# The first four tiles through the input projection together, and the sample tile in tenth place

### What does this kernel compute?

```
mod = (silu(c) @ w_ada + b_ada)                       # w_ada 1024 x 6144
sh1, sc1, g1, sh2, sc2, g2 = split(mod, 6)
h = rmsnorm(x, norm1_g) * (1 + sc1) + sh1
q, k, v, gz, r, bg, cg, hin = split(h @ w_in)          # w_in 1024 x 3088
logd = log_sigmoid(gz @ w_gate_up + b_gate) / 16
o, state = gla_recurrence(q, k, v, logd, state)        # 4 heads
o = rmsnorm(o, gla_norm_g) * silu(r)
u = cg * hin
yc = bg * (w0*u[t-2] + w1*u[t-1] + w2*u[t])            # 512 channels
x = x + g1 * (concat(o, yc) @ w_out)
h = rmsnorm(x, norm2_g) * (1 + sc2) + sh2
x = x + g2 * (square(relu(h @ w_up)) @ w_down)         # width 4096
y = rmsnorm(x, final_g)
```

### What does the change do?

The tiles 0 to 3 are projected together: their normed and transposed activations stand side by side as 512 columns, and each group of w_in is applied to all four when it has landed (bgz, v, bqk, r, bH, bC, bB). Gate, scan, convolution and the products of these tiles work on 512 columns too; attention and state stay one tile after the other. The loads of w_in come in the order vg, qk, r, H, C, B. The output projections of the first five tiles are moved into the stages of tiles 5 and 6. The scale's blocks of w_ada come ahead of the shift's; the transposed tiles 0 and 1 are modulated on VectorE, 2 and 3 on ScalarE. There are two more buffers for x in the first pass, which share memory with the four tiles' activations, so that the loads of tiles 5 and 6 wait for the last B group; the load of tile 4 waits for vg. The sample tile goes from place 6 to place 9, and blocks of w_ada and w_up are loaded at other stages. The diff, cut to its core:

```diff
-SPOS = 6
+NB = 4
+
+SPOS = 9
 LAG = 3
 NBLK = 9
 NU = NBLK * NE
 
...
+VECS = (1, 0, 2, 4, 3, 5)
...
+ADA_SLOT = (0, 1, 2, 0, 1, 2, 1, 2, 0, 1, 2, 0)
+MOD_AT = {6: 6, 7: 7, 8: 9, 9: 8, 10: 10, 12: 11}
...
+
+def late_outs(k):
+
+    return {5: (0, 1, None), 6: (2, 3, 4)}.get(k, (k - 2 if k > 6 else None, None, None))
+
+
 def pe_order():
 
-    for j in range(4):
-        yield "mod", j
+    yield "mod", 0
     yield "T", 0
-    for k in range(NT):
+    yield "mod", 1
+    yield "T", 1
+    yield "mod", 2
+    yield "T", 2
+    yield "T", 3
+    yield "mod", 3
+    yield "bgz", 0
+    yield "v", 0
+    yield "bgu", 0
+    yield "bgu", 1
+    for j in (1, 2, 3):
+        yield "v", j
+    for m in range(4):
+        yield "bqk", m
+    yield "r", 0
+    yield "r", 1
+    yield "att", 0
+    yield "r", 2
+    yield "r", 3
+    yield "bH", 0
+    yield "o", 0
+    yield "kv", 0
+    for c in (1, 2, 3):
+        yield "bH", c
+    yield "att", 1
+    yield "oT", 0
+    yield "T", 4
+    yield "bC", 0
+    yield "o", 1
+    yield "kv", 1
+    for c in (1, 2, 3):
+        yield "bC", c
+    yield "att", 2
+    yield "oT", 1
+    for k in range(NB, NT):
+        head, mid, end = late_outs(k)
         yield "gz", k
         yield "H", k
-        if k >= 2:
-            yield "out", k - 2
-        if k >= 1:
+        if head is not None:
+            yield "out", head
+        if k > NB:
             yield "att", k - 1
-        yield "C", k
+            yield "C", k
         yield "gu", k
         yield "v", k
-        if k == 1:
+        if k == NB:
+            yield "o", 2
+            yield "kv", 2
+            for c in range(3):
+                yield "bB", c
+            yield "att", 3
+            yield "oT", 2
+            yield "bB", 3
+            yield "C", k
             yield "mod", 4
-        if k >= 1:
-            yield "o", k - 1
-            yield "kv", k - 1
-        if k == 1:
+        yield "o", k - 1
+        yield "kv", k - 1
+        if mid is not None:
+            yield "out", mid
+        if k == NB:
             yield "mod", 5
             yield "sel", (4, 0)
         if k == LAST:
             yield "T", NT
         yield "r", k
-        if k == 1:
+        if k == NB:
             yield "sel", (4, 1)
-        if 4 <= k <= 9:
-            yield "mod", k + 2
+        if k in MOD_AT:
+            yield "mod", MOD_AT[k]
         yield "T", (k + 1 if k < LAST else NT + 1)
-        if k == 1:
+        if k == NB:
             yield "sel", (5, 0)
+        if end is not None:
+            yield "out", end
         yield "B", k
-        if k == 1:
+        if k == NB:
             yield "sel", (5, 1)
         yield "qk", k
-        if k >= 1:
-            yield "oT", k - 1
+        yield "oT", k - 1
...
+                elif what == "bgz":
+                    b = take((what, i))
+                    pe.wait_ge(in_vg, 16)
+                    for t in range(NB):
+                        emptied(("T", t))
+                    group(b, pb[b][0:16, :], lambda kc: w_vg[:, kc, 512:528], lambda kc: hTb[:, kc, :], 8)
+                elif what == "bgu":
+                    b = take((what, i))
+                    emptied(("bgz", 0))
+                    pe.matmul(pb[b][:, :], lhsT=wg_sb[0:16, i * 128:(i + 1) * 128], rhs=gzb, start=True, stop=True).then_inc(full[b], 1)
+                elif what in ("bqk", "bH", "bC", "bB"):
+                    w, arrived = {"bqk": (w_qk, in_qk), "bH": (w_H, in_H), "bC": (w_C, in_C), "bB": (w_B, in_B)}[what]
+                    pe.wait_ge(arrived, 16)
+                    b = take((what, i))
+                    group(b, pb[b][:, :], lambda kc: w[:, kc, i * 128:(i + 1) * 128], lambda kc: hTb[:, kc, :], 8)
...
-            yield "sq", 0
-            yield "sq", 1
-            for k in range(NT):
-                if k >= 2:
+            for n in range(4):
+                yield "sq", n
+            yield "bT", 2
+            yield "bT", 3
+            yield "sq", 4
+            yield "bgz", 0
+            yield "v", 0
+            yield "bgu", 0
+            yield "v", 1
+            yield "bln", 0
+            yield "v", 2
+            yield "beq", 0
+            yield "v", 3
+            yield "r", 0
+            yield "r", 1
+            yield "kT", 0
+            yield "r", 2
+            yield "r", 3
+            yield "bH", 0
+            yield "bH", 1
+            yield "o", 0
+            yield "bH", 2
+            yield "bH", 3
+            yield "kT", 1
+            yield "oT", 0
+            yield "o", 1
+            yield "kT", 2
+            yield "oT", 1
...
+                if k == NB:
+                    yield "o", 2
+                    yield "kT", 3
+                    yield "sq", 5
+                    yield "oT", 2
...
+                elif what == "bC":
+                    filled((what, i))
+                    emptied(("bH", i))
+                    b = U[what, i][0]
+                    dve.tensor_tensor(out=u_b4[:, i, :], in0=pb[b][:, :], in1=z_b4[:, i, :], op=ALU.mult).then_inc(free[b], 1)
...
                     pool.dma_start(out=wmix[:, 0:4224], in_=w_vgd).then_inc(in_vg, 16)
+                    pool.dma_start(out=mix_chunk[4], in_=w_qkd).then_inc(in_qk, 16)
+                    pool.dma_start(out=mix_chunk[2], in_=w_rd).then_inc(in_r, 16)
                     pool.dma_start(out=mix_chunk[0], in_=w_Hd).then_inc(in_H, 16)
                     pool.dma_start(out=mix_chunk[1], in_=w_Cd).then_inc(in_C, 16)
-                    pool.dma_start(out=mix_chunk[2], in_=w_rd).then_inc(in_r, 16)
                     pool.dma_start(out=mix_chunk[3], in_=w_Bd).then_inc(in_B, 16)
-                    pool.dma_start(out=mix_chunk[4], in_=w_qkd).then_inc(in_qk, 16)
...
-                s = n % NX
-                if n >= NX:
-                    sp.wait_ge(out_x[s], 16 * (n // NX))
+                s = x_slot(n)
+                if s >= NX:
+
+                    filled(("bB", 3))
...
-            for n in range(1, NX):
+            for n in range(1, NB):
                 load_x(n)
+            sp.wait_ge(in_vg, 16)
+            load_x(NB)
+            load_x(5)
+            load_x(6)
...
-            for k in range(2, NT + 1):
-                store_x1(k - 2)
-                load_x(k + 3)
+            for k in range(5, NT + 1):
+                for j in late_outs(k) if k < NT else (LAST - 1,):
+                    if j is not None:
+                        store_x1(j)
+                        if j < 5 or j >= 7:
...
+
+                    pool.wait_ge(out_x[5], 16)
+                    pool.wait_ge(out_x[6], 16)
                     for q in range(2):
-                        pool.memset(qmz[q], 0.0).then_inc(cleared, 1)
+                        pool.memset(qmz[q], 0.0).then_inc(qm_clear, 1)
+                elif what == "tap":
+                    emptied(("bC", i))
+                    pool.tensor_tensor(out=z_b4[:, i, :], in0=u_b4[:, i, :], in1=V(wc[:, 2, i:i + 1], [[0, 512]]), op=ALU.mult).then_inc(tap_c, 1)
```

More of the change, by code:

```diff
@@ L176, in bank_uses @@
     for what, i in pe_order():
-        if what == "T":
+        if what in ("bgz", "bgu", "bqk", "bH", "bC", "bB") or (what in ("v", "r") and i < NB):
+            use((what, i), FIRST[ring_first[0] % 5])
+            ring_first[0] += 1
+        elif what == "mod" and i < 4:
+            use(("mod", i), (0, 2, 3, 0)[i])
+        elif what == "T" and i < NB:
+            use(("T", i), 4 + i)
+        elif what == "T":
             bank = 7 if i != NT else 2
@@ L284, in build_program @@
         fg_row = fgv[:, :]
-        xr = [sb(f"xr{i}", [128, D]) for i in range(NX)]
+        xr5 = [sb(f"xr{i}", [128, D]) for i in range(NX)]
         xn = [sb(f"xn{i}", [128, D], BF16) for i in range(2)]
@@ L312, in build_program @@
         rl = [er[:, :], u_p[:, :, :].rearrange("p c t -> p (c t)")[:, 0:512]]
+        xr = [t[:, :] for t in xr5] + [h2x[:, i, :] for i in range(2)]
+        hTb = h2b.rearrange("p (k t) -> p k t", k=8)
+        f3, f4, f5 = [pre_chunk[i].bitcast(F32) for i in (3, 4, 5)]
+        z_b4, u_b4 = [a.rearrange("p (c t) -> p c t", c=4) for a in (f3, f4)]
+        elb, cumb, ekb = f3[:, 0:1024], f3[:, 1024:2048], f4[:, 0:1024]
+        mixTb = pre_chunk[0].rearrange("p (c t) -> p c t", c=8)
+        eqb = late[:, 0:1024]
+        v_b4 = late[:, 1024:2048].bitcast(BF16)
+        qinb = [tmpG[:, 512 * i:512 * (i + 1)].bitcast(BF16).rearrange("p (c t) -> p c t", c=2) for i in range(2)]
+        kinb = G[1][:, 0:512].bitcast(BF16).rearrange("p (c t) -> p c t", c=2)
+        gzb = er[0:16, :]
         ss = sb("ss", [128, 6])
@@ L372, in h_dst, with v_of, sr_of, er_of @@
             return h2T[(j // 2) % 2][:, kc, (j % 2) * 128:(j % 2 + 1) * 128]
+        def v_of(i):
+            return v_b4[:, 512 * i:512 * (i + 1)] if i < NB else v_bf[i % 2]
+        def sr_of(i):
+            return f5[:, 512 * i:512 * (i + 1)] if i < NB else sr[i % 2]
+        def er_of(i):
+            return flat(hin) if i < NB and i % 2 else er[:, :]
```

(121 more changed lines are left out.)

332 lines of the change are left out of this document (211 added, 121 removed).

### What does the profiler show before the change?

One profiled execution on the slowest core, in us unless ns is written; L12 is line 12 of the kernel. 1 busy time (PEld: TensorE's weight loads), 2 busy tenths in 40 slices (PEclk: granted clock), 3 DMA queues, 4 the chain that ended last, 5 costly groups with the idle time before them and its releaser, 6 DMA issues.

```text
span 919.7 us, 19944 instructions; the slowest of 8 cores (912.5 to 919.7 us)
## 1 busy us (share of the span) xinstructions
PE 828.0 (90%) x7386; PEld 575.9 (63%) x7386; DVE 367.5 (40%) x747; ACT 305.0 (33%) x798; POOL 258.2 (28%) x282
## 2 busy tenths in 40 slices
PE   0157799998999999997999999999999999999995
PEld 0145377766667777674466666666666666666663
DVE  0013245546546555562144325253242533435132
ACT  2003254563255456532222223232232322322121
POOL 4112245665566566462002003020010201002021
PEclk9999799999899999998899999999999999999998
DMA  9999418543386381169950202002020010201010
GB/s 174 195 170 170 77 47 213 137 112 93 70 209 137 79 184 66 48 137 189 173 127 1 92 1 93 1 24 70 1 92 1 28 66 1 92 1 47 1 43 29
DMA packets 16983, 80.28 MB, mean 87 GB/s; under 512 B 2020, under 2 KB 2804, under 8 KB 12152
## 3 DMA queue, kind: packets, MB, share of 16 engines
q0 software_dynamic: 5184, 37.78, 24.0%
q1 hardware_dynamic: 11704, 41.21, 13.6%
HBM read 96.65 MB, written 20.12 MB: 127 GB/s over the span
## 4 chain that ended last, share of the span: by engine, by line
PE 86%; DMA 6%; issue 2%; DVE 2%; ACT 2%; POOL 1%; another core or an unknown queue 1%; POOLq 0%; ACTq 0%; DVEq 0%
PE pb L396 53%; PE pb L561 26%; DMA wmix<-w_in_C 4%; DMA wpre<-w_ada 2%; PE pb L424 2%; PE pb L430 1%; PE pb L456 1%; DVE h2T L880 0%; PE pb L475 0%; PE pb L494 0%; PE pb L522 0%; PE pb L488 0%; PE pb L504 0%; PE pb L490 0%
## 5 line engine op out<-in xcount | busy, mean ns | idle before, releaser
L396 PE MATMUL pb<-hT,wmix 128*128 128x128 bf16 (+1 forms) x2312 | 147.9, 226 | 19.6 <-DMA wmix<-w_in_H 5.6
L1209 POOL TENSOR_TENSOR xr<-xr,tmpG 128x512 f32<-128x512 f32 x34 | 42.1, 1266 | 429.7 <-DVE tmpG L1001 429.7
L396 PEld LDWEIGHTS pb<-hT,wmix 128*128 128x128 bf16 (+1 forms) x2312 | 138.1, 101 | 27.2 <-issue 23.9
L396 PE MATMUL pb<-h2T,wpre 128*128 128x256 bf16 (+1 forms) x1152 | 126.5, 269 | 0.1
L396 PE MATMUL pb<-h2T,wmix 128*128 128x256 bf16 (+1 forms) x1152 | 124.8, 267 | 0.0
L396 PEld LDWEIGHTS pb<-h2T,wpre 128*128 128x128 bf16 x1152 | 108.2, 99 | 19.7 <-issue 0.6
L396 PEld LDWEIGHTS pb<-h2T,wmix 128*128 128x128 bf16 x1152 | 107.7, 98 | 19.4
L740 ACT ACTIVATE er<-pb 128x512 f32<-128x512 f32 x68 | 40.6, 597 | 236.5 <-PE pb L396 236.5
L1154 POOL TENSOR_TENSOR xr<-xr,tmpG 128x512 f32<-128x512 f32 x34 | 43.0, 1264 | 120.9 <-DVE tmpG L902 120.7
L740 ACT ACTIVATE u_p<-pb 128x512 f32<-128x512 f32 x68 | 40.6, 597 | 83.4 <-PE pb L396 83.4
L396 PE MATMUL pb<-wmix,hT 128*128 128x512 bf16 x272 | 68.0, 396 | 0.0
(11 more groups left out here) (153 smaller groups left out, 1130.9 us busy)
## 6 DMA issues: line engine op xcount, KB each, us to landing
wpre<-w_ada POOLq DMA_DIRECT2D x12, 1024.0 KB, 12.7
x_spill<-xr SPq DMA_DIRECT2D x17, 512.0 KB, 2.7
xr<-x_spill SPq DMA_DIRECT2D x17, 512.0 KB, 4.2
xr<-xp SPq DMA_DIRECT2D x16, 512.0 KB, 3.8
yp<-xr SPq DMA_DIRECT2D x16, 512.0 KB, 3.1
wpre<-w_up POOLq DMA_DIRECT2D x4, 1024.0 KB, 11.1
wmix<-w_up POOLq DMA_DIRECT2D x4, 1024.0 KB, 22.0
wmix<-w_down POOLq DMA_DIRECT2D x4, 1024.0 KB, 23.2
```

The costliest lines, as they stand in the source:

```text
L396: m = pe.matmul(out, lhsT=lhsT(kc), rhs=rhs(kc), start=(kc == 0), stop=(kc == nk - 1))
L1209: pool.tensor_tensor(out=x[:, half * 512:(half + 1) * 512], in0=x[:, half * 512:(half + 1) * 512], in1=tmpG[:, half * 512:(half + 1) * 512 ...
```

### What were the times without the change?

| what | us |
|---|---|
| median of 3 runs | 922.42 |
| the profiled execution's own time | 921.25 |
| its span on the slowest core (core 1) | 919.7 |
| TensorE busy in the span | 828.0 |
| VectorE, ScalarE, GpSimd busy | 367.5, 305.0, 258.2 |
| a block of w_ada (1 MB), from issue to landing, median | 12.7 |
| w_in_vg, w_in_H, w_in_qk (1 MB each), from issue to landing | 28.0, 34.1, 57.0 |
| a tile of x (0.5 MB), from issue to landing, median | 3.8 |

### Faster or slower?

Run time went up by 2.0%.

The changed kernel takes 942.03 us (median of 4 runs) beside 922.24 us before (4 runs), a ratio of 1.0202 with a 95% interval of 1.0178 to 1.0227: it is slower by 2%.

The account below looks back on a forecast made before the run. It took the kernel, where the change acts, as bound by loads feeding one tile at a time. Terms: 3.5 + 32 - 5 - 6 - 8 - 4 - 2 = 10.5 us saved, giving about 912 us, 8 times in 10 between 899 and 920.

Parts of the forecast that it names:

- Should bring everything forward by about 3.5 us: At the start: moving the fifth tile's load (0.5 MB) and issuing w_ada earlier gain about 3.5 us.
- the gate chain: In the four-tile stage: ScalarE stands behind the fifth tile's square, which costs about 6 us of waits.
- The load of a tile: In the fifth tile's stage: tile 5's load waits for the last B group and takes 3.8 us.
- Those waits should nearly vanish: Between w_in groups: four tiles give about 7.6 us of matmuls against about 6 us between landings, so TensorE hardly waits.
- the net gain of the four-tile stage: From the first w_in group on: some 32 us saved, less 5, 6, 8 and 4 us given back.
- 32 us to be had: From the first w_in group on: about 20 us idle and 12 us of slow work, saved if TensorE were dense and fast.
- slow starts: At the first w_in groups: matmuls still run at the low rate, costing about 5 us.
- the fifth tile's stage: ScalarE and VectorE stand in order behind tile 5's load; late copies and selections cost about 8 us idle, 4 at low clock.
- The sample tile itself: At the sample tile: clearing the buffer qmz beside it costs about 2 us.
- The strongest way to the other side: In-order stalls of the fifth stage and late outputs lower the clock across two stages: 20 us more, about 932 us.

### Why was the prediction wrong?

The forecast was 912 us, 10.5 us less than before; measured were 941.05 us, 18.8 us more. The main cause is that tiles of x (0.5 MB each) came late, and that TensorE, ScalarE and VectorE, which keep a fixed order, stood in front of them with urgent work behind. Tiles 1 to 4 came late because their loads shared the DMA engines with megabytes of weights, a tile for the MLP's first block because the store and load of its buffer met two blocks of w_up, and tile 5 because its load waits for a buffer (it was issued at 129.5 us). In the changed kernel TensorE's first product of w_in begins at 63.9 us, and at 49.0 us before, because the tiles 1 to 3, needed much later before, are now needed first, and the last of them is there only at 52.9 us.

The proof is that edits which only move x loads, weight loads, squares and scalings in the queues and lists, with the same matmuls and the same bytes, take the kernel from 941.05 to 913.7 us, 1.0% below the kernel before. The four steps, one on top of the other: 7.5 us from issuing two blocks of w_up in two stages and not in one, 2.4 us from putting the loads of the tiles 1 to 3 between the blocks of w_ada, 12.2 us from moving tile 4's square and scaling behind more urgent work, 5.2 us from doing the same with tile 5's.

Point by point:

- **"Should bring everything forward by about 3.5 us": this is the step that failed.** The prediction took the blocks of w_ada for what limits the start, and counted their earlier issue, and the load of tile 4 moved out of their way, as a gain. The first product came 14.9 us later and not 3.5 earlier, an error of 18.4 us in one term. From 5 us to 100 us the DMA engines were busy without a break (a share of 1.01), and earlier weights meant later x: tile 1's square began at 36.1 us, and before at 20.3. With only the clearing of buffers put back ahead of w_ada, so that those loads were issued 1.7 us later, it began at 19.4 again, tile 3's square at 35.9 in place of 52.9, and the first product at 47.5 in place of 63.9. The kernel still took 939.8 us, for a wait of 10.05 us that the late start had hidden took the place; it is told below under the gate chain.
- **The load of a tile was taken at 3.8 us, the median of all 16.** Most of those are issued after the start. The three that the change needs first were issued between 4 and 6 us and were used from 36, 44 and 53 us. In the kernel before, too, the loads of the tiles 1 to 4 took 16.1 to 37.5 us to land. The median hid this and no wait of TensorE told of it, but the trace showed it load by load, and tile 1's square stood waiting until 20.3 us.
- **"Those waits should nearly vanish", and the net gain of the four-tile stage: right in sum, in part by luck.** From 32 us to be had the prediction took 5, 6, 8 and 4 for slow starts, chains and the fifth tile's stage, which leaves 9; from the first product to tile 5's stage the kernel before took 122.2 us and the changed one 110.8, with the output projections and the block of w_ada that it still owes counted in, which is 11.5 less. No wait for a group of w_in is left. But the chain priced at 6 cost nothing here (next point), and two waits of 1.3 and 4.3 us for VectorE had no term.
- **The gate chain behind the fifth tile's square, 6 us: the mechanism was right, but hidden, and the size was half.** The gate's small product needs a copy by ScalarE, which stands in its list behind the square of tile 4, and so behind that tile's load. In the changed kernel the late start covered it. With the tiles 1 to 3 in time it appeared as a wait of 8.8 to 10.05 us, and it is why putting those tiles in time saved only 3.4 us by itself (937.6 us). Its removal was worth 12.2 us, for the matmuls after the wait were slow too, at a granted clock of 0.66.
- **The fifth tile's stage, 8 us idle and 4 at a low clock: about right for the idle time.** TensorE waited 4.7, 1.3 and 3.0 us there, 9.0 in all, and the granted clock was 0.67 from 140 to 160 us; what that clock cost was not measured by itself. Letting ScalarE and VectorE do other work ahead of tile 5 took 4.1 us off the first of the waits (5.9 to 1.7) and 5.2 us off the time.
- **Left out of the sum: what the later sample tile does to the loads of w_up.** With the sample in tenth place, two blocks of w_up are issued together in tile 14's stage; a store of x took 10.9 us in place of 2.7, TensorE waited 6.3 us (0.9 at the same place before) and then ran 16 matmuls in 6.4 us that otherwise take 3.6. Issuing them in two stages gave back 7.5 us. In the stages of tiles 5 and 6, which hold the late output projections, the trace has 4.4 us of waits (1.3, 1.2 and 1.8) that the kernel before had not; moving those projections was not tried.
- **The sample tile itself, 2 us for clearing a buffer beside it: about right in size.** Its two waits grew from 2.2 and 1.3 us to 2.8 and 2.5, by 1.7 in all. The clearing (3.6 us on GpSimd) stands only ahead of the second, and whether it is what made that wait longer was not tried.
- **The strongest way to the other side**, 932 us, was told as in-order stalls of the fifth tile's stage and the late output projections. The side was right and the stalls were in-order ones, but the largest sat at the first transposes and behind w_up.

The order of the losses in the changed kernel is shown by the traces. What tile 4's and tile 5's lists would give without the tiles 1 to 3 in time was not tried, nor what such moves would give the kernel before; so how much of the last 1.0% is due to the four tiles together is not shown.

### What carries over to other kernels?

When a change makes several tiles needed at once at the start, look up, load by load, when each of them lands among the weights, not the median time of such a load: a transfer that nobody waited for has no visible cost. In an engine that keeps its order, place work that stands on a transfer behind all that doesn't need it, and expect that removing one such wait shows the next. A large restructuring that comes out slower may still be right: take its waits by source and move the lists before judging it.

### What did the runs show of the hardware that was not expected?

Here 1.7 us decided 17. With w_ada issued from 1.55 us, tile 1 was used from 36.1 us; with w_ada issued from 3.23 us, from 19.4 us. In both, the DMA share is about 1.0 from 20 us to 100 us. The Trainium skill, page "DMA: Bandwidth & Descriptors", section "Issuing engines are not separate DMA queues", says that transfers issued by different engines run on the same 16 DMA engines and interleave. The traces agree: beside GpSimd's weights a 0.5 MB load of x issued by SyncE took up to 47.1 us to land, and 2.6 us at the least. How the engines divide their time between an x tile and a block of weights no run here isolated. Putting a 0.5 MB tile behind each 1 MB block in the one queue gave regular landings: the squares of tiles 1, 2 and 3 began at 16.8, 25.0 and 33.1 us.
